# Queries and keys normalised and rotated by blocks in the QKV stage instead of by tiles in the attention

## The edit

The order of the six blocks becomes keys, four blocks of queries, values. In each of the first five, when the sums of squares of a block are complete, ScalarE takes the square root of that block's 36 columns of `hs`, and VectorE takes their reciprocal, multiplies the block (all nine tiles, 128 x 2304) by it and by the gain, and rotates it in place in three parts of three tiles through a scratch tile `turn`. GpSimd rotates nothing; `qr`, `t0`, `t1` and `vb` are gone. TensorE transposes queries and keys out of `qkv` and multiplies with the values in `qkv`, and its 32 attention steps are written out instead of looped. `take_v` is gone from ScalarE. The outputs of keys leave from `qkv` when the QKV stage is over.

```diff
@@ attention_loads
-            qkv_pair(0, P_QKV)
+            qkv_pair(4, P_QKV)
...
-            with sp.Fori(0, 5) as i:
-                qkv_pair(1, P_QKV + 1, 1, i)
+            with sp.Fori(0, 4) as i:
+                qkv_pair(0, P_QKV + 1, 1, i)
+            qkv_pair(5, P_QKV + 5)
...
-            sp.wait_ge(rope, ROPE * 7)
-            sp.dma_start(k_prompt[0, 0].rearrange("w h d -> w (h d)"), qr[:, 1024:1280]).then_inc(kv_out, 16)
+            sp.wait_ge(rope, 1)
+            sp.wait_ge(tm_free, 70)
+            sp.dma_start(k_prompt[0, 0].rearrange("w h d -> w (h d)"), qkv[:, 7, 1024:1280]).then_inc(kv_out, 16)
@@ attention_pool
             pool.memset(kT[:, 1, :, :], 0.0).then_inc(zero_a, 1)
-            pool.memset(vb[:, 1, :], 0.0).then_inc(zero_a, 1)
...
-            rotate(pool, t1, rope, 1)
-            with pool.Fori(0, 6) as i:
-                rotate(pool, t1, rope, 2, i)
-            rotate(pool, t1, rope, 8)
@@ attention_act, end of qkv_block
                 hi(act, 1, P_QKV + 1 + b, m, i)
+                if not values:
+                    act.wait_ge(hs_ok, at(5 * b + 5, 5 * m, i))
+                    heads = hs[:, :, bass.ds(at(col // HD, 4 * m, i), 4)]
+                    act.activation(heads, heads, ACT.Sqrt, scale=1.0 / HD, bias=eps[:, :]).then_inc(hs_sq, 1)
...
-                if c % 4 == 3:
-                    take_v(c // 4 + 1, i)
@@ attention_dve
+            def head_norm(b, col, gain, m=0, i=None):
+
+                heads = hs[:, :, bass.ds(at(col // HD, 4 * m, i), 4)]
+                block = qkv[:, :, bass.ds(at(col, 256 * m, i), 256)].rearrange("p t (h d) -> p t h d", d=HD)
+                dve.wait_ge(hs_sq, at(b + 1, m, i))
...
+                dve.reciprocal(heads, heads).then_inc(hs_rc, 1)
+                dve.wait_ge(hs_rc, at(b + 1, m, i))
+                dve.tensor_tensor(block, block, heads.unsqueeze(3).to_broadcast([128, TT, 4, HD]), mult).then_inc(nrm, 1)
+                dve.wait_ge(nrm, at(2 * b + 1, 2 * m, i))
+                dve.tensor_tensor(block, block, gqk[:, gain, :].unsqueeze(1).unsqueeze(1).to_broadcast([128, TT, 4, HD]),
+                                  mult).then_inc(nrm, 1)
...
+            def rotate(b, col, m=0, i=None):
...
+                for part in range(3):
...
+                    tiles = slice(3 * part, 3 * part + 3)
+                    src = halves(qkv[:, tiles, bass.ds(at(col, 256 * m, i), 256)])
+                    cos = rot[:, 0, tiles, :].unsqueeze(2).to_broadcast([128, 3, 4, 32])
...
+                    for c in range(2):
+                        dve.tensor_tensor(straight[:, :, :, c], src[:, :, :, c], cos, mult).then_inc(turned, 1)
+                        dve.tensor_tensor(crossed[:, :, :, c], src[:, :, :, 1 - c], sin, mult).then_inc(turned, 1)
+                    dve.wait_ge(turned, at(n + 4, 18 * m, i))
+                    for c, op in ((0, sub), (1, add)):
+                        ins = dve.tensor_tensor(src[:, :, :, c], straight[:, :, :, c], crossed[:, :, :, c], op).then_inc(turned, 1)
...
+            sums(0, 1024)
+            dve.wait_ge(stat, 2)
+            head_norm(0, 1024, 1)
+            rotate(0, 1024)
             with dve.Fori(0, 4) as i:
-                sums(1, 1, i)
...
+                sums(1, 0, 1, i)
+                head_norm(1, 0, 0, 1, i)
+                rotate(1, 0, 1, i)
...
             dve.wait_ge(nsk_ok, 1)
-            dve.wait_ge(w_used, 2 * P_WO)
-            rotate(dve, t0, rope0, 0)
-            for t in range(6, TT):
-                head_norm(t)
             merge(0)
@@ attention_pe
             pe.wait_ge(tm_free, 70)
-            pe.wait_ge(zero_a, 2)
...
+            pe.wait_ge(rope, 5)
+            pe.wait_ge(zero_a, 1)
```

More of the change, by code:

```diff
@@ L466, in attention_act @@
             act.wait_ge(state_out, 32 * FI)
-            qkv_block(0)
+            qkv_block(0, 1024)
             with act.Fori(0, 4) as i:
[L469 to L472, removed]
+                qkv_block(1, 0, 1, i)
+            qkv_block(5, 1280, values=True)
             def take_piece(n, j, i=None):
@@ L578, in attention_act @@
             by_pairs(act, wo_tile)
[L580 to L609, removed]
         def attention_dve(dve):
@@ L641, in attention_dve @@
-            dve.wait_ge(hs_rc, 1)
-            for t in range(6):
-                head_norm(t)
+            def head_norm(b, col, gain, m=0, i=None):
+                heads = hs[:, :, bass.ds(at(col // HD, 4 * m, i), 4)]
+                block = qkv[:, :, bass.ds(at(col, 256 * m, i), 256)].rearrange("p t (h d) -> p t h d", d=HD)
+                dve.wait_ge(hs_sq, at(b + 1, m, i))
+                if i is not None:
+                    dve.sem_inc(hold_dve, 1)
+                dve.reciprocal(heads, heads).then_inc(hs_rc, 1)
[4 more added lines that the diff above has]
+                                  mult).then_inc(nrm, 1)
+                dve.wait_ge(nrm, at(2 * b + 2, 2 * m, i))
@@ new lines, in rotate, with halves @@
+            def rotate(b, col, m=0, i=None):
+                def halves(a):
+                    return a.rearrange("p t (h c d) -> p t h c d", c=2, d=32)
+                for part in range(3):
+                    n = 18 * b + 6 * part
+                    if n or i is not None:
+                        dve.wait_ge(turned, at(n, 18 * m, i))
+                    tiles = slice(3 * part, 3 * part + 3)
+                    src = halves(qkv[:, tiles, bass.ds(at(col, 256 * m, i), 256)])
+                    cos = rot[:, 0, tiles, :].unsqueeze(2).to_broadcast([128, 3, 4, 32])
+                    sin = rot[:, 1, tiles, :].unsqueeze(2).to_broadcast([128, 3, 4, 32])
+                    straight, crossed = halves(turn[:, 0]), halves(turn[:, 1])
+                    for c in range(2):
[4 more added lines that the diff above has]
+                        ins = dve.tensor_tensor(src[:, :, :, c], straight[:, :, :, c], crossed[:, :, :, c], op).then_inc(turned, 1)
+                dve.wait_ge(turned, at(18 * b + 18, 18 * m, i))
+                dve.sem_inc(rope, 1)
@@ L840, in probs, with output, step @@
                 ins.then_inc(p_t, 1)
-            def output(c, i=None):
+            def output(c):
                 n, g = c // 4, c % 4
-                if g == 0:
-                    pe.wait_ge(v_c, at(n + 1, 2, i))
-                pe.wait_ge(p_msk, at(c + 1, 8, i))
+                pe.wait_ge(p_msk, c + 1)
                 if c >= 2:
-                    pe.wait_ge(o_ok, at(c - 1, 8, i))
+                    pe.wait_ge(o_ok, c - 1)
                 for e in range(2):
                     for old, src in ((0, pc), (1, pp)):
-                        ins = pe.matmul(ps[64 * e:64 * e + 64, 1 + c % 2, 0:256], vb[:, (n + old) % 2, HD * g:HD * g + HD],
-                                        src[:, c % 2, 256 * e:256 * e + 256], start=old == 0, stop=old == 1)
+                        if n >= old:
+                            ins = pe.matmul(ps[64 * e:64 * e + 64, 1 + c % 2, 0:256],
+                                            qkv[:, n - old, 1280 + HD * g:1280 + HD * g + HD],
+                                            src[:, c % 2, 256 * e:256 * e + 256], start=old == 0, stop=old == 1 or n == 0)
                 ins.then_inc(o_full, 1)
-            def step(c, i=None):
-                probs(c, i)
-                if i is not None or c + 3 < GROUPS_A:
-                    scores(c + 3, i)
+            def step(c):
+                probs(c)
+                if c + 3 < GROUPS_A:
+                    scores(c + 3)
                 piece = piece_at(c)
                 if piece is not None and piece[0] <= 8:
-                    transposes(*piece, i)
-                output(c, i)
+                    transposes(*piece)
+                output(c)
             for j in range(3):
@@ L870, in attention_pe @@
             transposes(1, 1)
-            for_steps(pe, step)
+            for c in range(GROUPS_A):
+                step(c)
             pe.wait_ge(kc_in, 16)
@@ L907, in attention_pe @@
                     o = ps[64 * e:64 * e + 64, 2, 128 * g:128 * g + 128].rearrange("p (j n) -> p j n", j=2)
[L908 removed]
+                    pe.matmul(o, qkv[:, 8, 1280 + HD * g:1280 + HD * g + HD], pnT[:, h:h + 2, :], start=True, stop=False, skip_group_check=True)
                     for b in range(NB):
```

79 lines of the change are left out of this document (25 added, 54 removed).

## The computation

```python
def swa_project(h, w_qkv, q_norm, k_norm, pos):
    qkv = h @ w_qkv
    q, k, v = jnp.split(qkv, [N_HEADS * HEAD_DIM, (N_HEADS + N_KV_HEADS) * HEAD_DIM], axis=-1)
    ...
    q = rope(rms_norm(q, q_norm), pos)
    k = rope(rms_norm(k, k_norm), pos)
    return q, k, v
```

## Baseline

| | us |
|---|---|
| median of 3 runs | 2864.66 (2864.62 to 2865.44) |
| the profiled execution, its own time | 2864.08 |
| its span in the profile | 2862.3 |
| TensorE busy | 2722.0 (95% of the span) |
| VectorE busy | 1544.9 (54%) |
| ScalarE busy | 772.4 (27%) |
| GpSimd busy | 159.4 (6%) |

### Its profile

One profiled execution on the slowest core, in us unless ns is written; L12 is line 12 of the kernel. 1 busy time (PEld: TensorE's weight loads), 2 busy tenths in 40 slices (PEclk: granted clock), 3 DMA queues, 4 the chain that ended last, 5 costly groups with the idle time before them and its releaser, 6 DMA issues.

```text
span 2862.3 us, 44185 instructions
## 1 busy us (share of the span) xinstructions
PE 2722.0 (95%) x17738; PEld 2662.3 (93%) x17738; DVE 1544.9 (54%) x2338; ACT 772.4 (27%) x1206; POOL 159.4 (6%) x113
## 2 busy tenths in 40 slices
PE   6999999999999999999998967789999999999998
PEld 5999999999999999999998965569899999999998
DVE  3224666300655555555564279942375555555556
ACT  4232222311322222222233335532322222222221
POOL 0000000010000000000002024300200000000000
PEclk9999999999999999999999987788999999999999
DMA  3111112121111111111111110010111111111112
GB/s 117 37 51 45 40 46 56 50 67 53 38 46 45 45 45 45 45 45 45 45 45 50 37 43 1 20 30 23 38 46 46 46 46 46 46 46 46 46 45 71
DMA packets 191969, 130.50 MB, mean 46 GB/s; under 512 B 6052, under 2 KB 178940, under 8 KB 191868
## 3 DMA queue, kind: packets, MB, share of 16 engines
q1 hardware_dynamic: 181032, 123.74, 14.3%
q10 hardware_dynamic: 10868, 5.79, 0.7%
HBM read 123.32 MB, written 8.15 MB: 46 GB/s over the span
## 4 chain that ended last, share of the span: by engine, by line
PE 89%; DVE 6%; ACT 3%; issue 2%; DMA 0%; SPq 0%; DVEq 0%; POOL 0%; ACTq 0%; POOLq 0%
PE ps L329 69%; PE ps L1702 13%; PE ps L320 2%; PE ps L1734 2%; PE ps L893 1%; ACT pr L505 1%; DVE stt L660 1%; DVE sm L656 1%; DVE hl L1456 1%; PE ps L1755 1%; PE ps L910 0%; ACT sm L496 0%; DMA vecs<-in_ffn_conv_b 0%; PE ps L1664 0%; DVE x L1555 0%
## 5 line engine op out<-in xcount | busy, mean ns | idle before, releaser
L329 PE MATMUL ps<-hh,wh 128*128 128x384 f32 (+1 forms) x2616 | 854.0, 326 | 3.7 <-ACT rbc L1228 2.8
L329 PE MATMUL ps<-hh,wl 128*128 128x384 f32 (+1 forms) x2616 | 853.1, 326 | 0.0
L329 PE MATMUL ps<-hl,wh 128*128 128x384 f32 (+1 forms) x2616 | 852.5, 326 | 0.0
L299 ACT ACTIVATE wh<-wraw 128x1024 fp32r<-128x1024 f32 x200 | 212.3, 1062 | 1161.5 <-PE ps L329 1008.0
L329 PEld LDWEIGHTS ps<-hh,wh 128*128 128x128 f32 x2616 | 491.1, 188 | 4.9 <-ACT rbc L1228 3.8
L329 PEld LDWEIGHTS ps<-hl,wh 128*128 128x128 f32 x2616 | 491.0, 188 | 0.0
L329 PEld LDWEIGHTS ps<-hh,wl 128*128 128x128 f32 x2616 | 491.0, 188 | 0.0
L303 DVE TENSOR_TENSOR wl<-wraw,wh 128x1024 fp32r<-128x1024 f32 x200 | 247.7, 1239 | 398.2 <-ACT wh L299 397.0
L1481 DVE TENSOR_TENSOR a_sb<-ps,rbc 128x768 f32<-128x768 f32 x88 | 84.3, 958 | 465.4 <-PE ps L329 464.7
L329 PE MATMUL ps<-fh,wh 128*128 128x384 f32 (+1 forms) x1008 | 330.2, 328 | 5.3 <-DVE wl L303 5.3
L329 PE MATMUL ps<-fh,wl 128*128 128x384 f32 (+1 forms) x1008 | 330.7, 328 | 0.0
(11 more groups left out here) (240 smaller groups left out, 3290.7 us busy)
## 6 DMA issues: line engine op xcount, KB each, us to landing
wraw<-in_ffn_w_up SPq DMA_DIRECT2D x88, 512.0 KB, 3.8
wraw<-in_ffn_w_down SPq DMA_DIRECT2D x44, 512.0 KB, 3.6
wraw<-in_sgu_w_in SPq DMA_DIRECT2D x32, 512.0 KB, 4.3
wraw<-in_sgu_w_out SPq DMA_DIRECT2D x16, 512.0 KB, 4.4
wraw<-in_attn_w_qkv SPq DMA_DIRECT2D x12, 512.0 KB, 3.6
xin<-in_x_prompt SPq DMA_DIRECT2D x4, 1024.0 KB, 8.2
xm<-in_x_prompt SPq DMA_DIRECT2D x8, 512.0 KB, 3.6
wraw<-in_attn_w_o SPq DMA_DIRECT2D x8, 512.0 KB, 4.4
```

The lines of the kernel that those rows point to most:

```text
L299: act.activation(wh[:, s, :], wraw[:, s, :], ACT.Copy).then_inc(w_hi, 1)
L329: ins = pe.matmul(ps[:, BANK[area] + c, 0:cn], w[:, s, col:col + 128], mov[part][:, k, c0:c0 + cn], start=start and i == 0 and n == 0, sto ...
```

## Expected

TensorE was taken to bound the kernel (89% of the span), VectorE the attention. Gains of 18.9 and 25.2 us, 44.1 off 2864.08, gave 2820.0; the forecast was 2820.5 us, range 2812 to 2838.

## Measured

Change in run time: -1.5%.

The changed kernel takes 2821.53 us, the median of four runs (2819.29 to 2823.87), beside 2864.64 us before: a ratio of 0.9849 with a 95% interval of 0.9834 to 0.9864, 43.1 us less. Its profiled execution took 2819.29 us with a span of 2817.0. The forecast was 2820.5. The four runs of the changed kernel differ by 4.6 us, so that the forecast was met to 1 us is partly luck.

A forecast was written before the change was run, and what follows sets the result against it.

The forecast's parts named there:

- Start of the attention: First transposes no longer wait for `qr`; first exponentials at 1695.5 instead of 1714.36: gain 18.9 us, bounds 17.1 to 20.1.
- could have begun at 1705.9: Kernel before: first scores were copied from 1705.16, but VectorE, with norms of tiles 6 to 8 in front, merged at 1711.15.
- 28 intervals: Attention, between merges: without GpSimd work each takes 4.39 us, together 123.4 us against 148.6: gain 25.2 us.
- the two lengths of L678: Attention: VectorE's product takes 1.76 us while GpSimd rotates, 0.69 otherwise; afterwards always 0.69.
- QKV loop: VectorE's added 14.9 us a block (bounds 13 and 20) hides under TensorE's 25.9 us block: cost 0, bound 10 us.
- the prediction's 1.6 and 2 us: QKV loop: 1.6 us to spare before ScalarE's third bank, then 2 us of slack before TensorE wants the fifth bank.
- DMAs and TensorE's loop: Outputs leaving SP's queue at 1686 gain zero; writing out TensorE's loop gives nothing, its 3.30 us step fitting into 4.39.
- The clock rival: Attention: TensorE's clock falls from waits in every step, steps up to 6.6 us, total 2836 or 2851; chance 0.15.
- The range: Whole kernel: own range 2814 to 2828 from start bounds and 4.3 to 4.6 us a step; with rivals 2812 to 2838.
- the step's circle: Attention step: merge, ScalarE's `exps`, its `copy_prev`, next merge close as a circle of 4.39 us.

The follow-up runs named there:

- readers: The changed kernel plus GpSimd's old six element-wise instructions a tile, reading a constant table into scratch nobody reads: 2847.8 us, ratio 0.9944.
- writers: The changed kernel plus GpSimd instructions of the same number and length in the attention, all memsets of scratch that read nothing: 2822.25 us, ratio 0.9854.
- The kernels with more work: The changed kernel with five or thirteen extra 640-column VectorE products on scratch in each looped QKV block: 2828.06 and 2840.48 us.
- thirteen products: The changed kernel with thirteen extra 640-column VectorE products on scratch in each looped QKV block: 2840.48 us, ratio 0.9918.
- turned order: The changed kernel with ScalarE making the running copy of step c+4 before the exponentials of step c+3, not behind them: 2809.96 us, ratio 0.9814.

## Looking back

### Why the prediction was right

- **Start of the attention, 18.9 us.** Measured 18.6, or 18.0 counted from `rq`'s reciprocal (within the 17.1 to 20.1). The first transposes came at 1685.03 (1685.55 said), `copy_prev(0)` at 1692.09 (1691.1 to 1693.5), the exponentials at 1695.80 (1695.5). The last block's rotation ended at 1676.7 (near 1677). With the norms moved alone TensorE waited as long as before (12.26 us) and 3.5 us were won, so the term needs the rotation to leave too; that it needs the cover of the block of values is shown by the kernel without it, 17 us longer in its trace. The merge that "could have begun at 1705.9" is borne out: in the kernel with the norms alone it comes 20.9 us behind the memset of `kT`, which is 1705.9 on the clock of the kernel before.
- **28 intervals, 25.2 us.** Measured 25.8; 4.38 us each. The mechanism, GpSimd's work beside VectorE's products, was argued from the two lengths of L678; readers and writers show it, and narrow it to reads. The prediction named no instruction but that product, which bears 12 of the 28 us.
- **QKV loop, 0 us.** Block work 15.2 us (14.9 said), `lo` at 1599.61 (1599.4), first reduction at 1600.75 (1600.7), all in a stage that began 0.6 us sooner, so that reduction ends 1.0 us ahead of ScalarE's third bank (1602.42), not 1.6. The kernels with more work put TensorE's room at 3 us beyond 15.2, a block of 18.2 us; the prediction's 1.6 and 2 us beyond 14.9 make 18.5. VectorE was busy 19.9 us in 26, just under the 20 to 22.
- **DMAs and TensorE's loop, 0.** The second is shown by the kernel with only that; of the DMAs no run was made alone, and the trace shows no wait for them.
- **The clock rival** did not come: 0.99 over the intervals, with TensorE idle about 1.1 us a step. It was lower ahead of them (0.86 from 1685 to 1722.6, which the prediction's start had allowed for) and behind the last merge (0.76 from 1826 to 1840). There the tail up to the memset of `qm` took 13.1 us, 13.8 before and 10.9 to 11.0 in the three kernels where the clock stayed at 1.00 (readers, thirteen products, turned order); the prediction had left that tail as it was. The Trainium skill (TensorE: Matmul & The Clock Gate, A second HAM failure mode) speaks of swinging from short idles between groups of matmuls; over these intervals the traces show none.
- **The range.** The bounds of its own terms (a start of 20.1 us, 4.3 us a step) give 2816 as the lowest time, not the 2814 that it states; nothing hangs on it.
- **Missed:** the step's circle was named and taken as given. One link of it was only the order of two groups of instructions on ScalarE, worth 8.7 us in the intervals, a fifth of the whole change.

### What to carry to other kernels

Move elementwise work to the stage where the engine that does it has measured idle time, count what is queued behind it there, and keep last the piece that needs no such work: without that cover the kernel was 17 us longer in its trace, 20 by the medians. An engine that is "free" may still slow its neighbour by reading: look for one instruction with two lengths in the trace, the small ones too. When a step closes as a circle over two engines, ask of each link whether data or only the written order makes it.

### What the hardware showed that was not expected

- Instructions on four columns pay for a neighbour's reads as the wide ones do: 153 and 162 ns became 398, 383 and 288 on average, with GpSimd reading for 57.53 of 148.60 us.
- With GpSimd busy 60.46 us on memsets in the 122.80 us of the intervals, no VectorE instruction became longer.
- VectorE's products of 384 columns in runs of 32 take 0.55 us, and as the next one starts before the last has ended, one comes each 0.47 us.
- The granted clock stayed at 0.99 to 1.00 through 28 steps in which TensorE is busy three quarters of the time, and fell in some profiles and not in others behind them, up to the memset of `qm`: between 10.94 us at 1.00 and 14.38 us at 0.62 (the writers' kernel), for the same 7.45 us of VectorE work. What decides that was not settled.
